# A decoder layer whose history chunks are multiplied by the weights with or without their RMS factor

**Profiler page.** The page is one execution under the profiler, slowest core; times in us unless marked ns, Lnnn a source line. Parts: engine busy times, 40 slices in busy tenths (PEclk is TensorE's granted clock), DMA queues, the critical chain, the costliest instruction groups (busy, mean ns, idle before and its releaser), DMA issues. The chain is left out here.

```text
span 688.8 us, 13642 instructions; the slowest of 8 cores (676.9 to 688.8 us)
## 1 busy us (share of the span) xinstructions
PE 637.3 (93%) x5573; PEld 592.9 (86%) x5573; DVE 473.1 (69%) x754; ACT 381.5 (55%) x650; POOL 134.4 (20%) x200
## 2 busy tenths in 40 slices
PE   0899999999999999999996889999999999999994
PEld 0788989889898989877994666799999999999994
DVE  4859695969789595963781368487777777774432
ACT  4564937465575737472156477576555555554430
POOL 1451010202010010201010132023333333311121
PEclk9999999999999999999999799999999999999998
DMA  7560303040301304045959624455565655547511
GB/s 200 167 178 28 112 1 138 1 139 1 114 25 28 112 0 141 0 130 177 256 137 125 203 63 137 152 188 178 186 184 180 179 177 175 182 153 236 180 44 62
DMA packets 39446, 87.27 MB, mean 127 GB/s; under 512 B 7300, under 2 KB 19076, under 8 KB 39128
## 3 DMA queue, kind: packets, MB, share of 16 engines
q1 hardware_dynamic: 39384, 86.40, 42.0%
HBM read 76.84 MB, written 9.54 MB: 125 GB/s over the span
## 5 line engine op out<-in xcount | busy, mean ns | idle before, releaser
L1275 PE MATMUL ps<-h_hi,w_hi 128*128 128x256 f32 (+1 forms) x512 | 148.3, 290 | 12.6 <-DVE h_lo L794 6.3
L1275 PE MATMUL ps<-h_hi,s_hi 128*128 128x262 f32 x512 | 146.7, 286 | 2.4 <-DVE s_lo L806 2.4
L1277 PE MATMUL ps<-h_hi,w_lo 128*128 128x256 f32 (+1 forms) x512 | 146.1, 285 | 0.0
L1276 PE MATMUL ps<-h_lo,w_hi 128*128 128x256 f32 (+1 forms) x512 | 145.9, 285 | 0.0
L1277 PE MATMUL ps<-h_hi,s_lo 128*128 128x262 f32 x512 | 145.4, 284 | 0.0
L1276 PE MATMUL ps<-h_lo,s_hi 128*128 128x262 f32 x512 | 145.3, 284 | 0.0
L806 DVE TENSOR_TENSOR s_lo<-w_raw,s_hi 128x1024 fp32r<-128x1024 f32 x88 | 107.8, 1229 | 30.5 <-ACT s_hi L476 30.4
L476 ACT ACTIVATE s_hi<-w_raw 128x1024 fp32r<-128x1024 f32 x88 | 92.3, 1051 | 45.6 <-PE ps L1277 30.6
L1275 PEld LDWEIGHTS ps<-h_hi,w_hi 128*128 128x128 f32 x512 | 98.5, 192 | 16.1 <-DVE h_lo L794 7.3
L1276 PEld LDWEIGHTS ps<-h_lo,w_hi 128*128 128x128 f32 x512 | 99.3, 194 | 0.0
L1275 PEld LDWEIGHTS ps<-h_hi,s_hi 128*128 128x128 f32 x512 | 96.7, 189 | 2.8 <-issue 2.8
(11 more groups left out here) (185 smaller groups left out, 1195.8 us busy)
## 6 DMA issues: line engine op xcount, KB each, us to landing
w_raw<-in_w SPq DMA_DIRECT2D x100, 512.0 KB, 4.2
xT<-in_x_past SPq DMA_DIRECT2D x6, 1024.0 KB, 6.7
keys_of_window<-rot SPq DMA_DIRECT2D x7, 512.0 KB, 4.7
values_of_window<-vst SPq DMA_DIRECT2D x14, 256.0 KB, 5.0
vb<-values_of_window SPq DMA_DIRECT2D x17, 160.0 KB, 3.4
kf<-keys_of_window SPq DMA_DIRECT2D x5, 512.0 KB, 9.6
rope<-in_rope_past SPq DMA_DIRECT2D x7, 256.0 KB, 5.2
ks<-in_cache_k SPq DMA_DIRECT2D x4, 448.0 KB, 12.9
```

Of the source, the lines that this page charges most:

```text
L1275: e.matmul(out, st_hi, mv_hi, start=first, stop=False)
L1276: e.matmul(out, st_hi, mv_lo, start=False, stop=False)
L1277: return e.matmul(out, st_lo, mv_hi, start=False, stop=last)
```

**Starting point.**

| what | value |
|---|---|
| time, median of 3 runs | 691.28 us (686.73 to 691.92) |
| profiled execution | 690.61 us; span of its slowest core 688.8 us |
| spans of the 8 cores | 676.9 to 688.8 us |
| TensorE (PE) busy | 637.3 us, 93% of the span |
| VectorE (DVE) busy | 473.1 us, 69% |
| ScalarE (ACT) busy | 381.5 us, 55% |
| GpSimd (POOL) busy | 134.4 us, 20% |
| one transfer of a weight tile | 512 KB, 4.2 us from issue to landing |
| one transfer of a chunk of x | 1024 KB, 6.7 us from issue to landing |

**Task.**

```python
def rmsnorm(x, g):
    xf = x.astype(jnp.float32)
    y = xf * lax.rsqrt(jnp.mean(xf * xf, axis=-1, keepdims=True) + EPS)
    return (y * g.astype(jnp.float32)).astype(x.dtype)
def decoder_layer(x, pos, conv_a_hist, lru_h0, ffn_hist, attend, p):
    n, l, _ = x.shape
    h = rmsnorm(x, p['g_mix'])
    z = h @ p['w_in']
    xa, ga, q, k, v = jnp.split(z, [D_LRU, 2 * D_LRU, 2 * D_LRU + D_ATT, 2 * D_LRU + 2 * D_ATT], axis=-1)
    xa_ext = jnp.concatenate([conv_a_hist.astype(x.dtype), xa], axis=1)
    xa_c = causal_dwconv(xa_ext, p['conv_a_w'], p['conv_a_b'])
    hs = rg_lru(xa_c, lru_h0, p['lru_w_r'], p['lru_b_r'], p['lru_w_i'], p['lru_b_i'], p['lru_lambda'])
    ya = hs.astype(x.dtype) * jax.nn.gelu(ga)
    q = partial_rope(q.reshape(n, l, N_HEADS, HEAD_DIM), pos)
    k = partial_rope(k.reshape(n, l, N_HEADS, HEAD_DIM), pos)
    v = v.reshape(n, l, N_HEADS, HEAD_DIM)
    yb = attend(q, k, v).astype(x.dtype).reshape(n, l, D_ATT)
    x = x + jnp.concatenate([ya, yb], axis=-1) @ p['w_out']
    h = rmsnorm(x, p['g_ffn'])
    uf = h @ p['w_ffn_gate']
    uf_ext = jnp.concatenate([ffn_hist.astype(x.dtype), uf], axis=1)
    uc = causal_dwconv(uf_ext, p['conv_f_w'], p['conv_f_b'])
    x = x + (jax.nn.gelu(uc) * (h @ p['w_ffn_up'])) @ p['w_ffn_down']
    ...
```

**Change tried.** The history chunks no longer multiply x by `rstd` before the products. `h_hi` and `h_lo` are made of x times the gain; `rstd` is applied to what the products give: VectorE multiplies it onto `xa` as it reads the bank (`take_xa`, before a plain copy on ScalarE), onto the two rotary tables of the keys (`scale_table`), and ScalarE scales the values by it as it copies them (`rstd_v`, one number for each token on the partitions, from two small products). The low parts of a chunk are made by eight VectorE instructions (gain times x less the high part) where one subtraction of all eight slices stood. For chunk 0 VectorE does this instead of GpSimd. The splits of chunk c+1 now stand early in the loop of chunk c, ahead of the convolution. The last chunk (the core's own tokens) keeps its norm, which now stands behind `keys(c, 0)`. The first weight tile comes in two halves between the parts of x, the gains come first of all, and the vectors, gate weights and states come later in the queue. The squares of chunks 0 and 1 have a place of their own, and `rstd` has two buffers.

```diff
+            e.dma_start(gains[:], a["gains"]).then_inc(gains_loaded, 16)
             for i in range(4):
                 e.dma_start(xT[:, 2 * i:2 * i + 2, 0:C], a["x_past"][0, :, 2 * i:2 * i + 2]).then_inc(x0_loaded[i], 16)
-            load_w0(0)
-            e.dma_start(gains[:], a["gains"]).then_inc(gains_loaded, 16)
-            e.dma_start(lru_v[:], a["lru_v"]).then_inc(gains_loaded, 16)
-            for t in range(1, RAW):
+                if i in (1, 3):
+                    e.dma_start(w_raw0[0][:, khalf(i // 2)], a["w0"][0, :, khalf(i // 2)]).then_inc(w00_loaded[i // 2], 16)
+            for t in range(1, RAW + 3):
                 load_w0(t)
+            e.dma_start(lru_v[:], a["lru_v"]).then_inc(lru_loaded, 16)
             e.wait_ge(gw_zeroed, 1)
             for k in range(2):
                 for half in range(2):
                     q = slice(HD * half, HD * half + HD)
                     e.dma_start(gw[q, k, :, q], a["gates_w"][k, half]).then_inc(ga_loaded, 16)
+            for t in range(RAW + 3, 3 * JT):
+                load_w0(t)
+            load_rope(0)
+            load_x(1)
             e.wait_ge(zeroed, 1)
             e.dma_start(xe[:, :, X_SMP.start:X_SMP.start + HA], a["state_a"]).then_inc(par_loaded, 16)
             e.dma_start(h0[:], a["h0"]).then_inc(par_loaded, 16)
             e.dma_start(valid[:], a["valid"]).then_inc(par_loaded, 16)
...
             def split_h(c):
 
+                if c == 1:
+                    e.wait_ge(w0_lo, 3 * JT - 1)
+                elif c < LAST:
+                    e.wait_ge(summed, 3 * c)
                 for k in range(KD):
-                    e.wait_ge(normed, KD * c + k + 1)
-                    e.activation(h_hi[c % 2][:, k, 0:cols(c)], xT[:, k, 0:cols(c)], ACT.Copy).then_inc(hi_done, 1)
+                    if c == LAST:
+                        e.wait_ge(normed, k + 1)
+                        e.activation(h_hi[c % 2][:, k], xT[:, k], ACT.Copy).then_inc(hi_done, 1)
+                    else:
+                        e.activation(h_hi[c % 2][:, k, 0:C], xT[:, k, 0:C], ACT.Copy, scale=gains[:, 0, k:k + 1]).then_inc(hi_done, 1)
...
-                e.activation(dst, src, ACT.Copy).then_inc(v_out, 1)
+                if c < LAST:
+                    e.wait_ge(rstd_done, c + 1)
+                    e.activation(dst, src, ACT.Copy, scale=rstd_v[c % 2][:, m:m + 1]).then_inc(v_out, 1)
+                else:
+                    e.activation(dst, src, ACT.Copy).then_inc(v_out, 1)
...
+            e.wait_ge(gains_loaded, 16)
             for i in range(4):
                 e.wait_ge(x0_loaded[i], 16)
-                e.activation(sq[0][:, 2 * i:2 * i + 2, 0:C], xT[:, 2 * i:2 * i + 2, 0:C], ACT.Square).then_inc(sq0_done, 1)
-            split_w0(0)
-            root(0)
-            split_w0(1)
-            for k in range(KD):
-                e.wait_ge(normed, k + 1)
-                e.activation(h_hi[0][:, k, 0:C], xT[:, k, 0:C], ACT.Copy).then_inc(hi0_done, 1)
-                if k == 3:
-                    split_w0(2)
-            for t in range(3, 3 * JT):
+                for k in (2 * i, 2 * i + 1):
+                    e.activation(h_hi[0][:, k, 0:C], xT[:, k, 0:C], ACT.Copy, scale=gains[:, 0, k:k + 1]).then_inc(hi0_done, 1)
+                if i in (1, 3):
+                    e.wait_ge(w00_loaded[i // 2], 16)
+                    e.activation(w_hi[0][:, khalf(i // 2), 0:P], w_raw0[0][:, khalf(i // 2)], ACT.Copy).then_inc(w00_hi, 1)
+            for i in range(4):
+                e.activation(sq_first[:, 2 * i:2 * i + 2], xT[:, 2 * i:2 * i + 2, 0:C], ACT.Square).then_inc(sq0_done, 1)
+                if i == 1:
+                    split_w0(1)
+            for t in range(2, 3 * JT):
                 split_w0(t)
+                if t == 5:
+                    root(0)
                 if t == 6:
                     e.wait_ge(ga_loaded, 64)
                     e.activation(gw_hi[:], gw[:], ACT.Copy).then_inc(gw_hi_done, 1)
-                    e.wait_ge(gains_loaded, 16 * 2)
+                if t == 7:
                     e.activation(sp[:, 1], lru_v[:, 2], ACT.Abs).then_inc(sp_step, 1)
+                    tap0(0)
                     e.wait_ge(sp_step, 1)
                     e.activation(sp[:, 2], sp[:, 1], ACT.Exp, scale=-1.0).then_inc(sp_step, 1)
             for c in range(LAST):
@@ -594,24 +629,20 @@
                         e.wait_ge(sp_step, SOFTPLUS_STEPS)
                     rate(c - 1)
                     decay(c - 1)
-                take_xa(c)
-                tap0(c)
+                    carry_xa(c)
+                if c + 1 < LAST:
+                    split_h(c + 1)
                 if c:
+                    tap0(c)
                     root_of_u(c - 1)
-                else:
-                    root(1)
                 split_xc(c)
-                if c:
-                    root(c + 1)
-                take_pair(2 * c, cols(c), (k_done, 2 * c + 1), 1.0)
-                split_h(c + 1)
-                if c < START:
-                    for m in range(2):
-                        take_v(c, m)
-                take_pair(2 * c + 1, cols(c), (k_done, 2 * c + 2), 1.0)
-                if c >= START:
-                    for m in range(2):
-                        take_v(c, m)
+                root(c + 1)
+                take_pair(2 * c, C, (k_done, 2 * c + 1), 1.0)
+                if c + 1 == LAST:
+                    split_h(LAST)
+                take_pair(2 * c + 1, C, (k_done, 2 * c + 2), 1.0)
+                for m in range(2):
+                    take_v(c, m)
 
...
             def sum_squares(c):
-                s, n = sq[c % 2], cols(c)
+                s, n = squares(c), cols(c)
                 e.wait_ge(squared, c)
                 e.tensor_tensor(s[:, 0:4, 0:n], s[:, 0:4, 0:n], s[:, 4:8, 0:n], ALU.add).then_inc(summed, 1)
                 e.wait_ge(summed, 3 * c - 2)
                 e.tensor_tensor(s[:, 0:2, 0:n], s[:, 0:2, 0:n], s[:, 2:4, 0:n], ALU.add).then_inc(summed, 1)
                 e.wait_ge(summed, 3 * c - 1)
-                e.tensor_tensor(s[:, 0, 0:n], s[:, 0, 0:n], s[:, 1, 0:n], ALU.add).then_inc(summed, 1)
+                e.wait_ge(ms_done, c)
+                e.tensor_tensor(ssq[:, 0:n], s[:, 0, 0:n], s[:, 1, 0:n], ALU.add).then_inc(summed, 1)
 
             def invert(c):
                 e.wait_ge(root_done, c + 1)
-                e.reciprocal(rstd[:, 0:cols(c)], rstd[:, 0:cols(c)]).then_inc(rstd_done, 1)
+                ins = e.reciprocal(rstd[c % 2][:, 0:cols(c)], rstd[c % 2][:, 0:cols(c)])
+                if c < LAST:
+                    ins = e.reciprocal(rstd_v[c % 2][:], rstd_v[c % 2][:])
+                ins.then_inc(rstd_done, 1)
+
+            def take_xa(c):
+                e.wait_ge(rstd_done, c + 1)
+                e.wait_ge(xa_done, JT * (c + 1))
+                if c:
+                    e.wait_ge(xa_carried, c)
+                e.tensor_tensor(xe[:, :, HA:HA + C], ps[:, 0:JT, 0:C], across(rstd[c % 2][:, 0:C], JT), ALU.mult).then_inc(xa_scaled, 1)
...
+            def scale_table(c):
+                e.wait_ge(rope_loaded[c % 2], 16 * (c // 2 + 1))
+                t = rope[c % 2][:, :, 0:C]
+                e.tensor_tensor(t, t, across(rstd[c % 2][:, 0:C], 2), ALU.mult).then_inc(tabled, 1)
 
...
-                if c >= 2:
-                    e.wait_ge(v_done, 2 * (c - 1))
-                e.tensor_tensor(h_lo[c % 2][:, :, 0:n], xT[:, :, 0:n], h_hi[c % 2][:, :, 0:n].bitcast(F32), ALU.subtract).then_inc(lo_done, 1)
+                for k in range(KD):
+                    e.wait_ge(hi_done, KD * (c - 1) + k + 1)
+                    ins = e.scalar_tensor_tensor(out=h_lo[c % 2][:, k, 0:C], in0=xT[:, k, 0:C], scalar=gains[:, 0, k:k + 1],
+                                                 in1=h_hi[c % 2][:, k, 0:C].bitcast(F32), op0=ALU.mult, op1=ALU.subtract)
+                ins.then_inc(lo_done, 1)
+
+            def split_h_last():
+                e.wait_ge(hi_done, KD * LAST)
+                e.tensor_tensor(h_lo[LAST % 2][:], xT[:], h_hi[LAST % 2][:].bitcast(F32), ALU.subtract).then_inc(lo_done, 1)
 
             def split_w0(t):
-                e.wait_ge(w0_hi, t + 1)
-                if t == 1:
-                    e.wait_ge(w0_lo, 1)
+                e.wait_ge(w0_hi, t)
                 at_ = slice(t % JT * P, t % JT * P + P)
                 hi, lo = ((w_hi[0], w_lo[0]), (w_hi[1], w_lo[1]), (wv_hi, wv_lo))[t // JT]
...
+            e.wait_ge(gains_loaded, 16)
+            for k in range(KD):
+                e.wait_ge(hi0_done, k + 1)
+                e.scalar_tensor_tensor(out=h_lo[0][:, k, 0:C], in0=xT[:, k, 0:C], scalar=gains[:, 0, k:k + 1],
+                                       in1=h_hi[0][:, k, 0:C].bitcast(F32), op0=ALU.mult, op1=ALU.subtract).then_inc(lo0_done, 1)
+                if k % 4 == 3:
+                    at_ = khalf(k // 4)
+                    e.wait_ge(w00_hi, k // 4 + 1)
```

(191 more changed lines are left out.)

3 lines of the change are left out of this document (removed).

**Estimate beforehand.** TensorE was taken to bound the history chunks, busy 42.15 of 43 us. A gain of 3 us at the front and 2 us in later chunks made 5 us off 691, giving 686 us, range 677 to 696.

**Outcome.** Run time went up by 1.8%.

The changed kernel takes 702.66 us (median of 4 runs, 700.91 to 704.41) against 691.6 us: a ratio of 1.0179, with a 95% interval of 1.0146 to 1.0213. It is 11 us slower; 686 us was forecast.

A forecast was written before the change was run, and what follows sets the result against it.

The forecast's parts named there:

- The earlier start of the products: At the front, with chunk 0's norm taken out: products begin near 11 us in place of 18.11, 7 us earlier.
- Three of those 7 us kept: Front, up to chunk 1's sum of squares: of the 7 us won by the earlier start, 3 us count as gain.
- the limit at the transfers: Ahead of chunk 1's sum: about 8.7 MB at 188 to 197 GB/s takes 44 to 46 us, squares and sums following.
- The waits for low parts: Later chunks: TensorE's five waits for VectorE's low parts, 6.3 us, go; 2 of the 6 us counted as gain.
- may come as late: Later chunks: splits ahead of convolution and keys may make the value banks' release as late as the low parts were.
- about cancels the norm's 5.71 us: VectorE, later chunks: scaling `xa` and the table and making eight low parts about cancels the 5.71 us norm removed.
- The strongest way to a slower end: VectorE's order turns critical: 2 us more waiting in each of six chunks gives 698 us; no separate chance given.
- every slower end together: Whole kernel: the outcome of being slower, by over 1%, was given chance 0.16.
- 7.5 us of VectorE's time in 43 that looked spare: History chunks, 171 to 214 us: VectorE busy 35.47 of 43 us, counted as 7.5 us to spare.

**Why the prediction was wrong.**

- **Main cause.** VectorE's sums of squares of the next chunk, 2.3 us of work (3.0 us with the gaps), were moved behind the operation that waits for ScalarE's exponentials. Ahead of it they filled a wait that was there anyway; behind it they lengthen a loop through VectorE and ScalarE that sets when TensorE may start the next chunk. With those three operations put back and all else of the change kept, the kernel took 686.8 us, a ratio of 0.993 to the kernel before in place of 1.018. The kernel before with only those operations moved took 702.9 us, a ratio of 1.022.
- **The earlier start of the products, near 11 us and 7 us earlier:** right. They began at 10.7 us, where they had begun at 18.1.
- **Three of those 7 us kept at chunk 1's sum of squares:** too high. That sum came 1.3 us earlier in the mean over the cores (47.4 us against 48.7), and a chunk later the gain was gone (87.5 us against 87.1). The forecast put the limit at the transfers, with x of chunk 1 at 44 to 46 us and the sum soon behind. The transfers ran faster, 231 GB/s from 18 to 42 us in place of 188 to 197, and x landed at 42.1 us in place of 45.8, but the way from there to the sum took 6.1 us in place of 4.4: 1.9 for the squares, 1.7 until VectorE reached them (it had twelve taps of the convolution among its splits of the weights, and the rotary table to scale), and 2.4 for the sums. TensorE idled 10.4 us, and its clock fell to 1.2 GHz until about 53.5 us. With that idle time filled by products that serve nothing, the clock stayed at 2.4 GHz on seven cores and chunk 2's sum came 1.9 us earlier; the kernel took 699.8 us. With the low parts of the weights ahead of the taps and half of the values ahead of the sum it took 700.3 us, and chunk 2's sum came 6.8 us earlier, while chunk 1's did not move.
- **The waits for low parts, 6.3 us, would go, and 2 of the 6 us be kept:** the first half is right, the second is the step that failed. The waits for low parts went, but five waits of 8.8 us for the release of the value banks took their place, and the chunks stretched from 38.4 to 40.3 us. That the release "may come as late" was seen, and priced at a gain of 2 us; it was a loss of 7.7 us from chunk 2 to the last chunk. The forecast compared amounts of work ("about cancels the norm's 5.71 us"), and those it had nearly right: VectorE's busy time went down, from 473.1 to 464.0 us. It did not follow the order of the work, and took no account of the sums' new place. With the sums put back the chunks took 188.4 us, 4.3 us less than before, so a gain was there and the order undid it. The norm's 5.71 us was also the price in chunk 0, where GpSimd worked at the same time; in a steady chunk the same eight instructions took 3.26 us.
- **The strongest way to a slower end, VectorE's order turning critical at 2 us a chunk, 698 us:** in kind this is what happened, though not through the added work; every slower end together had been given a chance of 0.16, and the range ended at 696 us, below this case's own 698. It was held off by 7.5 us of VectorE's time in 43 that looked spare. Those microseconds were waits inside the loop, and no slack: moving 2.3 us of sums in the kernel before stretched its chunks from 38.4 to 40.7 us. The Trainium skill, "Perfetto Trace Analysis", section "Identifying the Most-Contended Engine", finds the engine to work on by the share of busy time and calls it a fair measure for VectorE. Here VectorE was busy 76% of a stretch (32.58 of 43 us) while its order set the pace, so the measurement decides.
- **The rest.** The last chunk lost 2.6 us and the attention 2.3 us, and the forecast had no term for either. The last chunk's loss goes with the place of the sums: it took 83.3 us with them put back, and 86.0 in the kernel before with them moved, against 83.5 before. The attention's loss does not: with the sums still behind, it took 76.1 us in the run with the filled idle time and 76.8 in the kernel before with the sums moved, both less than the 77.8 before. What lengthened it to 80.1 us after the change stays open.

**What to carry to other kernels.**

Before an operation is moved on an engine that works in order, look at the wait behind which it will stand: work that lies ahead of a wait is free up to the length of that wait, and behind it, where such a loop sets the pace, it costs its full time in every turn. An engine's idle share is no slack when the idle time is a wait for an engine that waits for it in turn; the period between two equal rows of its timeline tells whether such a loop sets the pace. And work begun earlier at the front gains only as far as the next fixed event is also earlier.

**What the runs showed of the hardware that was not expected.**

The clock fell after short waits too. Core 5 after, in the stretch behind the wait of 2.41 us that ended at 144.55 us:

```profile
144.50:146.00 1.50, 1.45 (x12) 1.48 (x13) 1.40 (x3) 1.49 (x2) 0.00 (x0) 0.97 0.00 0
146.00:149.50 3.50, 3.50 (x19) 3.50 (x19) 0.51 (x1) 3.50 (x9) 0.00 (x0) 0.52 0.64 245
```

It is at half behind that wait and behind the one of 2.42 us that ended at 265.51 us (0.60 and 0.55 from 265 to 269 us), and not behind the one of 2.40 us that ended at 225.18 us (1.00 from 225 to 231 us). The Trainium skill, "TensorE: Matmul & The Clock Gate", section "What's actually happening", has the same two levels, 1.2 and 2.4 GHz. In these chunks the half clock costs nothing: the next chunk begins 40.33 us later all the same, and only the wait ahead of it shrinks, from 2.41 to 0.89 us. Behind the hole of the front, where TensorE set the pace, the same fall cost some 2 us.
